# First transfers in parts over two queues, 512-column second feed-forward products, and five matmuls of zeros ahead of the first weights

**Profile.** How to read it: one execution, slowest core, us unless ns; L and a number is a source line. 1 busy time by engine, 2 the same in 40 slices (tenths; PEclk the granted TensorE clock), 3 DMA queues, 4 the chain that set the end, 5 groups by cost and what they waited for, 6 DMA issues and landing times.

```text
span 2226.4 us, 40024 instructions
## 1 busy us (share of the span) xinstructions
PE 2204.2 (99%) x16346; PEld 2105.6 (95%) x16346; DVE 1546.5 (69%) x2539; ACT 1206.5 (54%) x1978; POOL 511.9 (23%) x511
## 2 busy tenths in 40 slices
PE   8999999999999999999999999999999999999999
PEld 8999999999999999889989999899889999999899
DVE  7655877665765686865696597765865877777863
ACT  6444456444544445755565446654654666665652
POOL 1000522520450141331152001320430323230420
PEclk9999999999999999999999999999999999999999
DMA  9555435965795543655465564654655655563653
GB/s 293 180 163 182 149 120 151 231 194 178 201 219 178 171 152 101 199 187 186 162 220 173 175 209 164 212 172 161 219 185 160 196 154 178 161 200 111 214 179 104
DMA packets 425639, 397.58 MB, mean 179 GB/s; under 512 B 15311, under 2 KB 420943, under 8 KB 425456
## 3 DMA queue, kind: packets, MB, share of 16 engines
q1 hardware_dynamic: 411216, 375.03, 53.1%
q0 software_dynamic: 13200, 19.46, 3.9%
q10 hardware_dynamic: 1040, 0.52, 0.1%
HBM read 393.44 MB, written 9.54 MB: 181 GB/s over the span
## 4 chain that ended last, share of the span: by engine, by line
PE 93%; DVE 4%; ACT 1%; issue 1%; DMA 0%; SPq 0%; DVEq 0%; ACTq 0%
PE ps L1485 29%; PE ps L1483 20%; PE ps L1484 20%; PE ps L1481 18%; DVE t L1012 2%; PE ps L1760 1%; PE ps L1781 1%; PE ps L1777 1%; PE ps L1768 1%; PE ps L1570 0%; PE ps L1500 0%; DVE t L1210 0%; PE ps L1615 0%; DVE t L1047 0%; ACT t L704 0%
## 5 line engine op out<-in xcount | busy, mean ns | idle before, releaser
L1485 PE MATMUL ps<-t 128*128 128x256 f32 (+1 forms) x5696 | 1617.3, 284 | 0.0
L1483 PE MATMUL ps<-t 128*128 128x272 f32 (+1 forms) x3936 | 1132.8, 288 | 9.7 <-DVE t L1012 9.1
L1484 PE MATMUL ps<-t 128*128 128x272 f32 (+1 forms) x3936 | 1122.9, 285 | 0.0
L1485 PEld LDWEIGHTS ps<-t 128*128 128x128 f32 x5696 | 1075.6, 189 | 0.1
L1012 DVE TENSOR_TENSOR t<-t 128x1024 fp32r<-128x1024 f32 (+1 forms) x728 | 889.2, 1235 | 180.6 <-ACT t L704 180.4
L704 ACT ACTIVATE t<-t 128x1024 fp32r<-128x1024 f32 (+1 forms) x728 | 737.5, 1030 | 287.0 <-PE ps L1485 277.3
L1483 PEld LDWEIGHTS ps<-t 128*128 128x128 f32 x3936 | 742.6, 189 | 17.5 <-issue 12.3
L1484 PEld LDWEIGHTS ps<-t 128*128 128x128 f32 x3936 | 744.7, 189 | 1.5
L1481 PE MATMUL ps<-t 128*128 128x512 f32 x1760 | 617.4, 395 | 0.0
L1481 PEld LDWEIGHTS ps<-t 128*128 128x128 f32 x1760 | 330.6, 188 | 75.6
L629 POOL TENSOR_TENSOR t<-t 128x256 f32<-128x256 f32 x110 | 102.3, 930 | 727.8 <-ACT t L805 727.8
(11 more groups left out here) (173 smaller groups left out, 1400.0 us busy)
## 6 DMA issues: line engine op xcount, KB each, us to landing
t<-ffn_w_in SPq DMA_DIRECT2D x88, 1024.0 KB, 5.1
t<-ffn_w_gate SPq DMA_DIRECT2D x43, 1024.0 KB, 5.3
t<-ffn_w_up SPq DMA_DIRECT2D x43, 1024.0 KB, 7.0
t<-attn_w_qkv SPq DMA_DIRECT2D x72, 512.0 KB, 3.7
t<-ffn_w_down SPq DMA_DIRECT2D x32, 1024.0 KB, 5.2
t<-ffn_w_out SPq DMA_DIRECT2D x32, 1024.0 KB, 5.2
t<-w_in SPq DMA_DIRECT2D x28, 1024.0 KB, 4.9
t<-ffn_w_down SPq DMA_DIRECT2D x16, 768.0 KB, 4.7
```

The source lines that it names most:

```text
L1483: pe.matmul(o, hi, xhi, start=i == 0, stop=False)
L1484: pe.matmul(o, hi, xlo, start=False, stop=False)
L1485: ins = pe.matmul(o, lo, xhi, start=False, stop=i == r.nk - 1)
```

**Starting point.**

| | us |
|---|---|
| median of 3 runs | 2228.64 |
| lowest, highest | 2228.07, 2229.74 |
| profiled execution, its time | 2228.23 |
| its span | 2226.4 |
| PE busy (16346 matmuls) | 2204.2 |
| DVE busy | 1546.5 |
| ACT busy | 1206.5 |
| POOL busy | 511.9 |

**Reference program.**

```python
def rmsnorm(x, g):
    y = xf * lax.rsqrt(jnp.mean(xf * xf, axis=-1, keepdims=True) + EPS)
    return (y * g).astype(x.dtype)

def swiglu(x, w_gate, w_up, w_down):
    return (jax.nn.silu(x @ w_gate) * (x @ w_up)) @ w_down   # 1024 -> 2816 -> 1024

for l in range(2):                                           # first block
    h = h + 0.5 * swiglu(rmsnorm(h, ffn1_norm[l]), ...)
    h = h + mixer(rmsnorm(h, mix_norm[l])) @ w_out[l]
    h = h + 0.5 * swiglu(rmsnorm(h, ffn2_norm[l]), ...)
h = rmsnorm(h, final_norm)[:, N_META:]
# the second block has the same form, with 256 tokens
```

**Modification.** The first units are 256 columns wide. Their transfers and those of the residual are cut into five parts by blocks of rows (1, 1, 2, 2, 2), issued by ACT and SyncE; the high and low parts of four weight tiles are made block by block, each instruction for all four tiles. The first run takes four tiles. PE gets five float32 matmuls of 256 columns of zeros at its start. In the five feed-forward stages of 256 tokens, six of the eight output tiles of the second products take 512 and 256 columns; ACT then scales one half of the sum, and DVE adds the halves and the residual in two instructions.

```diff
+FIRST = [(0, 1), (1, 2), (2, 4), (4, 6), (6, 8)]
+WARM = 5
...
-                for n in ([2, 2] if s == 0 else [4]) + [1] * (2 * FCH - 4):
+                for n in [4] + [1] * (2 * FCH - 4):
...
+        def load_first(eng, i, u):
+            k0, k1 = FIRST[i]
+            wt, _, _, col, n = plan.units[u]
+            eng.dma_start(raw[:, u, k0:k1, :], wt[k0 * P:k1 * P, col:col + n].rearrange(
+                "(k p) n -> p k n", p=P)).then_inc(S[f"first{i}"], 16)
+        def first_pieces(ap, k):
+            if ap is raw:
+                return raw[:, 0:2, k, :].rearrange("p u (s n) -> p s u n", s=2)
+            return ap[:, 0:4, k, :].rearrange("p (s u) n -> p s u n", s=2)
+        def halves(s, r):
+            return STAGES[s][0] == FFN and joined(s)[0] and r.first + r.n < T0[s + 1]
...
-            residual(0, 2, "h0")
+            for i, (k0, k1) in enumerate(FIRST):
+                residual(k0, k1 - k0, f"h{i}")
+                if i >= 3:
+                    load_first(sp, i, 0)
+                load_first(sp, i, 1)
             for u, (wt, r0, nk, col, n) in enumerate(plan.units):
-                if u == 0:
+                if u < 2:
                     continue
-                if u == 2:
-                    residual(2, 2, "h1")
-                    residual(4, 4, "h2")
...
+                    if halves(s, r):                                     # ACT
+                        for j in range(r.n):
+                            t = r.first + j
+                            w.wait_ge(S["mm"], plan.summed[t])
+                            w.wait_ge(S["evac"], t - 1)
+                            act.activation(part[:, j, :], ps[:, r.banks[j], SEQ:2 * SEQ], ACT.Copy, scale=0.5).then_inc(S["half"], 1)
...
+            for i in range(3):                                           # ACT
+                load_first(act, i, 0)
...
-            high_x(0, 0)
-            high_x(0, 1)
-            highs(1)
-            for m in range(2, KC):
-                high_x(0, m)
-            highs(3)
+            for i, (k0, k1) in enumerate(FIRST):
+                for k in range(k0, k1):
+                    high_x(0, k)
+                w.wait_ge(S[f"first{i}"], 32)
+                for k in range(k0, k1):
+                    ins = act.activation(first_pieces(whi, k), first_pieces(raw, k), ACT.Copy)
+                    ins.then_inc(*((S["hi_first"], 1) if k < KC - 1 else (S["hi"], 4)))
...
+                        if halves(s, r):                                 # DVE
+                            w.wait_ge(S["half"], half_sums(s) + m + 1)
+                            dve.scalar_tensor_tensor(part[:, j, :], ps[:, r.banks[j], 0:SEQ], scale, part[:, j, :],
+                                                     ALU.mult, ALU.add).then_inc(S["dve"], 1)
+                            w.wait_ge(S["dve"], own.up())
+                            dve.tensor_tensor(residual(s, m, c0), part[:, j, :], residual(s, m, c0), ALU.add).then_inc(S["evac"], 1)
+                            continue
...
+            dve.memset(rs[:, 0:SEQ], 0.0).then_inc(S["warm"], 1)
...
-            low_x(0, 0)
-            low_x(0, 1)
-            lows(1)
-            for m in range(2, KC):
-                low_x(0, m)
-            lows(3)
+            for k0, k1 in FIRST:
+                for k in range(k0, k1):
+                    low_x(0, k)
+                for k in range(k0, k1):
+                    w.wait_ge(*((S["hi_first"], k + 1) if k < KC - 1 else (S["hi"], 4)))
+                    ins = dve.tensor_tensor(first_pieces(wlo, k), first_pieces(raw, k), f32(first_pieces(whi, k)), ALU.subtract)
+                    ins.then_inc(*((S["lo_first"], 1) if k < KC - 1 else (S["lo"], 4)))
...
-                        matmuls(r, range(FCH), lambda k, c0: (a[:, k, 0, 0:N], a[:, k, 1, 0:N]), ready)
+                        matmuls(r, range(FCH), lambda k, c0: (a[:, k, 0, 0:N], a[:, k, 1, 0:N]), ready,
+                                both=(lambda k: a[:, k, :, 0:N]) if halves(s, r) else None)
...
+            w.wait_ge(S["warm"], 1)
+            for _ in range(WARM):
+                pe.matmul(ps[:, 7, 0:SEQ], rs[:, 0:P], rs[:, 0:SEQ], start=True, stop=True)
```

More of the change, by code:

```diff
@@ L306, in weights_ffn @@
         for i in range(F // PAIR):
[L307 to L312, removed]
+            self.weights_pair(gate[0], gate[1] + i * PAIR, up[0], up[1] + i * PAIR)
         for i in range(D // PAIR):
@@ L358 @@
 SEMS = (
-    [f"raw{i}" for i in range(NRAW)] + ["vec", "square", "h0", "h1", "h2", "init", "const", "scr", "bands", "bias0", "bias1", "out"]
-    + ["hi", "lo", "mm", "evac", "set"]
+    [f"raw{i}" for i in range(NRAW)] + [f"{name}{i}" for name in ("first", "h") for i in range(len(FIRST))]
+    + ["vec", "square", "init", "const", "scr", "bands", "bias0", "bias1", "out"]
+    + ["hi", "lo", "warm", "hi_first", "lo_first", "mm", "evac", "set"]
     + ["act", "dve"]
@@ L368 @@
     + ["lamw", "smm", "seb", "sexp", "sdone"]
-    + ["part", "gated", "silu", "factor", "prod", "ah", "al"]
+    + ["part", "half", "gated", "silu", "factor", "prod", "ah", "al"]
     + ["shuf", "spun", "qk", "gate", "dsc", "dmax", "dexp", "dp", "turn", "at", "rsc", "rdec",
@@ L494, in made @@
             if e == 0:
-                return S["h0" if m < 2 else "h1" if m < 4 else "h2"], 16
+                return S[f"h{[m < end for _, end in FIRST].index(True)}"], 16
             return S["evac"], T0[e] - KC + m + 1
@@ L513, in joined, with loaded, half_sums @@
             return STAGES[s][1] == META, FCH * (ffn_of[s] - 3)
+        def load_first(eng, i, u):
[3 more added lines that the diff above has]
+                "(k p) n -> p k n", p=P)).then_inc(S[f"first{i}"], 16)
+        def loaded(u):
+            return S[f"raw{u % NRAW}"], 16 * ((u + 2) // NRAW)
+        def first_pieces(ap, k):
[4 more added lines that the diff above has]
+            return STAGES[s][0] == FFN and joined(s)[0] and r.first + r.n < T0[s + 1]
+        def half_sums(s):
+            return (KC - 2) * (ffn_of[s] - 3)
         def start_of(e):
@@ L563, in _ @@
             w = Waits(pool)
-            w.wait_ge(S["h2"], 16)
+            w.wait_ge(S[f"h{len(FIRST) - 1}"], 16)
             pool.dma_start(square[:, :, :], A["c_square"]).then_inc(S["square"], 16)
@@ L700, in highs @@
                     nk = plan.units[u][2]
-                    w.wait_ge(S[f"raw{u % NRAW}"], 16 * (u // NRAW + 1))
+                    w.wait_ge(*loaded(u))
                     if n >= NP:
@@ L980, in _ @@
             plan_piece = {r.first + j: r.piece + j for runs in plan.runs for r in runs for j in range(r.n)}
-            wt, r0, nk, col, n = plan.units[0]
-            act.dma_start(raw[:, 0, 0:nk, 0:n], wt[r0:r0 + nk * P, col:col + n].rearrange(
-                "(k p) n -> p k n", p=P)).then_inc(S["raw0"], 16)
+            for i in range(3):
+                load_first(act, i, 0)
             log_exp()
@@ L986, in _ @@
             w.wait_ge(S["set"], 1)
-            high_x(0, 0)
-            high_x(0, 1)
-            highs(1)
-            for m in range(2, KC):
-                high_x(0, m)
-            highs(3)
+            for i, (k0, k1) in enumerate(FIRST):
[5 more added lines that the diff above has]
+                    ins.then_inc(*((S["hi_first"], 1) if k < KC - 1 else (S["hi"], 4)))
+            hi.up(4)
             for m in range(KC):
+                if m == 4:
+                    highs(4)
                 squared(0, m)
@@ L1438, in _ @@
             w.wait_ge(S["set"], 1)
-            low_x(0, 0)
-            low_x(0, 1)
-            lows(1)
-            for m in range(2, KC):
-                low_x(0, m)
-            lows(3)
+            for k0, k1 in FIRST:
[5 more added lines that the diff above has]
+                    ins.then_inc(*((S["lo_first"], 1) if k < KC - 1 else (S["lo"], 4)))
+            lo.up(4)
             for m in range(KC):
+                if m == 4:
+                    lows(4)
                 added(0, m)
@@ L1472, in matmuls @@
                     o = ps[:, r.banks[j], 0:N]
-                    if i % 8 == 0:
+                    if i % 8 == 0 and r.piece:
                         w.wait_ge(S["lo"], piece + 1)
@@ L1491, in ready @@
                     w.wait_ge(S["xl"], KC * r.stage + k + 1)
+                    if r.piece == 0:
+                        w.wait_ge(*((S["lo_first"], k + 1) if k < KC - 1 else (S["lo"], 4)))
                 matmuls(r, range(KC), lambda k, c0: (x[:, k, 0, c0:T], x[:, k, 1, c0:T]), ready, hook,
@@ L1511, in ffn @@
                 runs = plan.runs[s]
[L1512 to L1516, removed]
+                project(runs[0], normed(s, 6) if s else None)
                 for r in runs:
@@ L1530, in ffn @@
                         w.wait_ge(S["msr2"], 1)
-                    project(r)
+                    project(r, normed(0, 5) if (s, t) == (0, 4) else None)
                 def ready(k):
```

**Outcome.** The edit hardly moved the run time (-0.35%).

| | before | after |
|---|---|---|
| median, us | 2229.19 (6 runs beside the change) | 2221.23 (6 runs) |
| lowest, highest | 2228.07, 2231.34 | 2220.51, 2223.76 |
| profiled execution, its time and span | 2228.23, 2226.4 | 2221.26, 2219.4 |
| PE busy, matmuls | 2204.2, 16346 | 2202.9, 15696 |
| idle on PE ahead of the first product | 9.06 | 1.19 + 2.17 |

The ratio of after to before is 0.9965 (95% interval 0.9952 to 0.9978), about 7.8 us faster; the spans of the two traces differ by 7.0 us. The forecast was 2220.4 us.

A forecast was written before the change was run, and what follows sets the result against it. PE was taken as the bound. Start 4.9 us (3 us earlier, plus 2.4 for zeros, less 0.5 for waits) and second products 3.3 make 8.2: 2228.6 - 8.2 = 2220.4 us, range 2217.0 to 2223.8.

The forecast's parts named there:

- Bound: Whole kernel: PE bounds nearly everywhere, busy 2204.2 of 2226.4 us; added ACT and DVE instructions fall where both are mostly idle.
- Second products: Second feed-forward products: 0.350 us a step instead of 0.356, over 660 steps 3.7 us at most; 3.3 us taken.
- First product: Kernel start: with one block and its split, PE starts its first product at 6.0 us, 3 us earlier.
- Zeros: Kernel start: zeros move PE's slow pace, 18 matmuls at 0.256 against 0.123 us, into idle time; 2.4 us gained.
- Waits between the parts: Kernel start: 0.5 us taken off for waits, as about 3.2 MB must come in beside 12 us of products.
- The rival: Kernel start: ragged parts put all 96 first matmuls at half pace, 12.8 us more, ending at 2233 us; chance of slower 0.03.

**Why the prediction was right in its total, and where its terms missed.**

The change is 7.8 us faster by the timed runs (2221.2 against 2229.2 us). The main cause is the work taken off PE, which is busy for 99% of the time: 660 matmuls fewer in the second feed-forward products, 4.5 us. These second products alone in the old kernel gave 4.2 us by the timed runs (ratio 0.9981) and 0.9 us in each of the five stages. The rest is the new start. Alone it gave 3.3 us (ratio 0.9985); single traces had it 2.5 us ahead by the second stage (the whole change) or only 0.5 us (the start alone), so its size is less certain than that of the second products.

- *Bound.* The prediction took PE as the bound and ACT and DVE as free. That held: splitting the 512 column matmuls of the second products again, with the new ACT and DVE instructions left in, brought a stage back from 185.24 to exactly 186.15 us.
- *Second products, put at 3.3 us.* The mechanism was right, the size too small: 4.5 us. The failed step is the 0.350 us for a step of a 512 and a 256 column matmul, which was read from the first products. In the second products that pair takes 0.3483 us, against 0.3552 for three matmuls of 256. A difference of 0.006 us was formed from two stretches of 10 and 14 steps; over 131 steps it is 0.0069. The sum slipped too: 660 x 0.006 us is 4.0 us, and 3.8 us with the unrounded difference, not 3.7; and the 0.4 us taken off it for the added ACT and DVE instructions cost nothing. Why the pair is 0.0017 us quicker there was not looked into. The Trainium skill, page "TensorE: Matmul & The Clock Gate", section "Back-to-back issue gap", gives 2.5 ns over the columns' own time for an isolated matmul at full clock; a matmul fewer brought 6.9 ns here, and the measurement decides.
- *First product, put at 6.0 us.* It came at 7.44 us. The prediction counted the bytes that the first products need, not those issued beside them: the up part of 128 KB was issued at 1.65 us and used at 5.94, with 512 KB of gate on the other queue. With that part issued second by ACT it was used at 4.54 us and the first product started at 6.03 us. With the issue order of the change, other traces had it at 7.94 and 7.96 us. Two queues didn't bring more bytes: from 4 to 6 us the kernel moved 343 GB/s before, with 0.64 of 0.68 MB on one queue, and 318 GB/s after, with 0.40 MB on one and 0.23 on the other. The Trainium skill, page "DMA: Bandwidth & Descriptors", section "Issuing engines are not separate DMA queues", says that transfers run on the same 16 DMA engines whoever issues them, and that issuing from several engines only saves issue time; these rates agree.
- *Zeros, put at 2.4 us.* This is the term that missed most. The 2.4 us were read as pace alone; of the 18 matmuls behind the first product before, most stood 0.227 us apart and three 0.36 to 0.46 us, so about 0.5 us of it was start and waits. PE's pace did rise, the first products stood 0.125 us apart, but 2.17 us without work had come between, and the granted clock then read 0.50: 15 products at half pace (1.2 instead of 2.4 GHz). That the pause did it is shown from two sides: with ten zeros, which reach up to the first product, and with the pause cut to 0.85 us by an earlier up part, no product went at half pace. Slow steps and small waits behind the first product cost 2.47 us before and 1.60 after. Without any zeros a trace was only 0.48 us behind at the second stage, half of that by a later landing.
- *Waits between the parts, put at 0.5 us.* None of note came in the change: at half pace PE needed the parts no sooner than they arrived. With the first up part issued earlier and full pace they were there, 1.16 + 0.4 us.
- *The rival, parts that arrive raggedly and all 96 first products at half pace, 2233 us.* The fall of the clock was real, but it lasted 3.4 us.

So in the trace of the change the start gave 2.5 us where 4.9 were forecast, by 1.62 us of earlier start and 0.87 us of pace; the second products gave 4.5 instead of 3.3. The errors went against each other: that the total of 7.0 us by trace comes so near to 8.2 is in part luck.

**What to carry to other kernels.**

On a kernel whose PE is always busy, count the matmuls and take the price of one fewer from a whole run of steps; a few nanoseconds a step decide, and they don't show in ten steps. Dummy matmuls pay only if they reach nearly up to the first real one: what matters is the pause between them (0.85 us held the pace here, 2.17 us lost it), and one zero too many costs its own length (about 0.7 us on average here). When a first transfer is cut, look at everything issued before and beside the part that is needed first, on all queues, and again at the second part.

**What the runs showed of the hardware that was not expected.**

Behind a pause of 2.12 to 2.17 us the granted clock fell to 0.50 in each of three traces with five zeros (the change, the new start alone, and the 512 column matmuls split again); pauses of 0.85 and 0.99 us in the kernel with the first up part issued second didn't lower it, and nothing between was tried. The point at which the zeros themselves came to full pace varied from trace to trace: at 4.3 us, only behind the last of them (5.2 us), or at 7.3 us with ten. The low clock also came where PE was not idle: behind some 2.8 us of small float32 matmuls (33 rows) that end near 67 us, in three of the seven traces that were taken of changed kernels, and cost 1.5 us each time (some 14 products at half pace). In the kernel with the first up part issued second they end some 2 us earlier; windows of it:

```profile
65.00:67.00 2.00, 2.00 (x10) 1.52 (x9) 1.25 (x3) 1.95 (x4) 0.00 (x0) 0.71 1.03 323
67.00:69.00 2.00, 2.00 (x11) 2.00 (x11) 1.53 (x12) 0.87 (x1) 0.51 (x1) 0.50 1.05 351
```

In the change's own trace the same place reads 1.00. What decides between the two was not tested. Three other traces (the second products alone, no zeros, ten zeros) have such a fall near 865 us instead (0.52 to 0.65 in windows of 3 and 4 us); the next mark stood no later for it, as PE without the fall waits 0.8 us just behind. Falls at chance places may be part of the scatter of the times, as the 11 runs of the new start alone have a mean granted clock from 1.000 down to 0.998. But their two groups lie some 3.5 us apart and one fall costs 1.5 us at most here, so what parts the groups stays open. The Trainium skill, page "TensorE: Matmul & The Clock Gate", section "Part 1: The HAM clock gate", names two levels, half and full, and these traces agree: 0.50 and 1.00 wherever a stretch holds only one.

The slow products of a cold start are not in that number. Before, and without zeros, the first products stood 0.23 us apart with a granted clock of 1.00; in these traces only a fall from the high level shows. The distance between starts is the safer reading.
